# Plain transposes for four of six RMS norms, the reciprocal root applied at the evictions, and most low halves on VectorE

### What is the reference?

```python
def rms_norm(x, g):
    y = xf * lax.rsqrt(jnp.mean(xf * xf, axis=-1, keepdims=True) + EPS)
    return (y * g).astype(x.dtype)
...
h = rmsnorm(x, norm_ffn_g)              # norm 1, first block
...                                     # x = x + (silu(h @ gate) * (h @ up)) @ w_ffn_out; x = rmsnorm(x, final_norm_g)
h = rms_norm(x, pre_mix_g)              # norm 2
z = h @ w_in                            # za (gelu), q, k, v (MoBA attention), zc (GLU, 31-tap conv)
x = x + rms_norm(concat(ya, yb, yc) @ w_out, post_mix_g)
h = rms_norm(x, pre_x_g)                # norm 4
m = rms_norm(mem, mem_g)                # norm 3
x = x + rms_norm(memory_cross_attention(h, m, w_xq, w_xkv, w_xo), post_x_g)
h = rms_norm(x, pre_ffn_g)              # norm 5
f = jnp.square(jax.nn.relu(h @ w_ff1)) @ w_ff2
x = x + rms_norm(f, post_ffn_g)
```

### Which lines change?

Norms 1, 2, 4 and 5 turn the raw x by transposes, without waiting for its root; `ones` times `diag` (`rep_made`) then spreads the root along the partitions into a bank, ScalarE copies it to `rep`, and the evictions of the products multiply by it (token-wise outputs by the `rstd` column). Norm 5 needs none: the root goes as its square into the last post norm (`inv`). For norms 2 and 4 the transposes and `rep_made` are put between the two groups of a product. The evictions of q, k and the cross attention's q move from ScalarE to VectorE. GpSimd keeps odd low halves only in the products from zc to kv2; all others are VectorE's.

```diff
+        pool_groups = {g for key in ("zc", "q2", "k2", "za", "v2", ("kv", 1), ("kv", 2)) for g, _ in chunks[key]}
+
         def by_pool(g):
 
-            return g % 2 == 1 and g != 1
+            return g % 2 == 1 and g in pool_groups
...
+                r = rstd[:, 2 * k + t:2 * k + t + 1]
+                if k == POST + 2:
+                    pool.tensor_tensor(r, v, neg_half[:, 0:1], ALU.pow).then_inc(sem.pool_step, 1)
+                    pool.wait_ge(sem.pool_step, me.step())
+                    pool.tensor_tensor(r, r, inv[:, t:t + 1], ALU.mult).then_inc(sem.rstd, 1)
+                else:
+                    pool.tensor_tensor(r, v, neg_half[:, 0:1], ALU.pow).then_inc(sem.rstd, 1)
+                me.seen("rstd")
...
+            def ffn_scale():
+
+                for t in range(TT):
+                    r, a, b = rstd[:, 10 + t:11 + t], inv[:, t:t + 1], inv[:, TT + t:TT + t + 1]
+                    pool.wait_ge(sem.rstd, me.counts["rstd"] - TT + 1 + t)
+                    pool.tensor_tensor(a, r, r, ALU.mult).then_inc(sem.pool_step, 1)
+                    pool.wait_ge(sem.pool_step, me.step())
+                    pool.tensor_scalar(b, a, 1 / math.sqrt(D), None, ALU.mult).then_inc(sem.ffn_scale, 1)
...
-                if n != 3:
-                    act.wait_ge(sem.w_used, me.used)
                 for q in range(4):
+                    if n == 1:
+                        act.wait_ge(sem.w_used, me.used - 2 if q < 2 else me.used)
+                    elif n != 3 and q == 0:
+                        act.wait_ge(sem.w_used, me.used - (n in (2, 4)))
...
+            def rep_out():
+                act.wait_ge(sem.rep_made, me.seen("rep_made"))
+                f(rep[:, :], bank[4][:, 0:T], ACT.Copy).then_inc(sem.rep_out, 1)
...
-                act.wait_ge(sem.w_used, me.used)
-                b0, _ = me.pair()
-                f(h_act, b0[:, :], ACT.Tanh, scale=0.5).then_inc(sem.hid_t, 1)
+                act.wait_ge(sem.hid_g, me.seen("hid_g"))
+                f(h_act, h_tmp, ACT.Tanh, scale=0.5).then_inc(sem.hid_t, 1)
...
-                copy_pair(zg[:, 0, :], zg[:, 1, :], sem.za_in, 1.0, ACT.Gelu)
+                act.wait_ge(sem.w_used, me.used)
+                for t, b in enumerate(me.pair()):
+                    f(zg[:, t, :], b[:, :], ACT.Gelu, scale=rstd[:, 4 + t:5 + t]).then_inc(sem.za_in, 1)
...
+            def rep_wait():
+                dve.wait_ge(sem.rep_out, me.seen("rep_out"))
+
+            def scaled_in(dst, done, scale):
+
+                dve.wait_ge(sem.w_used, me.used)
+                for d, b in zip(dst, me.pair()):
+                    stt(d, in2(b[:, :]), scale, rep_2(), MUL, MUL).then_inc(done, 1)
...
-                        tt(o, bank[4 + 2 * t + c][:, :], o, ADD).then_inc(sem.x_ready, 1)
+                        stt(o, bank[4 + 2 * t + c][:, :], rstd[:, 2 + t:3 + t], o, MUL, ADD).then_inc(sem.x_ready, 1)
 
             def hidden1(c):
+                dve.wait_ge(sem.w_used, me.used)
+                b0, b1 = me.pair()
+                tt(in2(h_tmp), in2(b0[:, :]), rep_2(), MUL).then_inc(sem.hid_g, 1)
                 dve.wait_ge(sem.hid_t, me.seen("hid_t"))
-                b0, b1 = me.pair()
-                stt(h_tmp, h_act, 1.0, b0[:, :], ADD, MUL).then_inc(sem.dve_step, 1)
+                stt(h_tmp, h_act, 1.0, h_tmp, ADD, MUL).then_inc(sem.dve_step, 1)
...
+                rep_wait()
+                b0, b1 = me.pair()
+                tt(in2(cs), in2(b1[:, :]), rep_2(), MUL).then_inc(sem.zc_g, 1)
+                tt(in2(cx), in2(b0[:, :]), rep_2(), MUL).then_inc(sem.zc_in, 1)
+                dve.wait_ge(sem.zc_in, me.seen("zc_in"))
                 dve.wait_ge(sem.zc_t, me.seen("zc_t"))
 
-                stt(glu[:, :, DW_TAPS - 1:], in2(cs), 1.0, in2(me.pair()[0][:, :]), ADD, MUL).then_inc(sem.zc_in, 1)
-                dve.wait_ge(sem.zc_in, me.seen("zc_in"))
+                stt(glu[:, :, DW_TAPS - 1:], in2(cs), 1.0, in2(cx), ADD, MUL).then_inc(sem.dve_step, 1)
+                dve.wait_ge(sem.dve_step, me.step())
...
-            norm_diag(1)
             split_low(me.used + LEAD)
             norm_split(1)
+            norm_diag(1)
...
-            norm_diag(2)
             ahead_of(("kv", 0), "C")
             norm_split(2)
+            norm_diag(2)
             ahead_of("zc", "C")
             zc_in()
             ahead_of("q2", "C")
             conv_dw(0, 8)
+            scaled_in((q2[:, 0:2, :], q2[:, 2:4, :]), sem.qk2_in, 0.125)
             ahead_of("k2", "C")
             conv_dw(8, 17)
+            scaled_in((k2[:, 0:2, :], k2[:, 2:4, :]), sem.qk2_in, 1.0)
...
-            norm_diag(4)
             ahead_of(("kv", 3), "T")
             norm_split(4)
-            for c in range(2):
-                ahead_of(("xq", c), "C")
-            for i in range(2):
-                x_max(i)
-                x_norm(i)
+            norm_diag(4)
+            ahead_of(("xq", 0), "C")
+            rep_wait()
+            scaled_in((x_q[:, 0:2, :], x_q[:, 2:4, :]), sem.xq_in, 1 / 16)
+            ahead_of_half(("xq", 1), 0)
+            x_max(0)
+            x_norm(0)
+            ahead_of_half(("xq", 1), 1)
+            scaled_in((x_q[:, 4:6, :], x_q[:, 6:8, :]), sem.xq_in, 1 / 16)
...
+            def turn_x(t, kts, last):
+
+                for kt in kts:
+                    o = (kt % 2) * T + t * P
+                    ins = turn(bank[4 + kt // 2][:, o:o + P], x[:, t, kt * P:(kt + 1) * P])
+                    if last and kt % 2:
+                        ins.then_inc(sem.turned, 1)
+
+            def turn_top():
+
+                pe.wait_ge(sem.x_ready, 2)
+                for q in range(2):
+                    turn_x(0, (2 * q, 2 * q + 1), False)
+                    turn_x(1, (2 * q, 2 * q + 1), True)
+
+            def turn_bottom():
+                for t in range(TT):
+                    pe.wait_ge(sem.x_ready, 3 + t)
+                    turn_x(t, range(4, KD), t == 1)
+
+            def turn_all(ready):
+                for t in range(TT):
+                    pe.wait_ge(sem.x_ready, ready + 1 + t)
+                    turn_x(t, range(KD), t == 1)
+
+            def rep_made():
+                for t in range(TT):
+                    pe.wait_ge(sem.diag, me.seen("diag"))
+                    ins = mm(bank[4][:, t * P:(t + 1) * P], ones[:, :], diag[:, t, :], start=t == 0)
+                ins.then_inc(sem.rep_made, 1)
...
-                products(("wo_bottom", c), "T", kt0=4, fresh=c == 0, tile0=c == 1, first=False)
-            norm()
+                products(("wo_bottom", c), "T", kt0=4, fresh=c == 0, tile0=c == 1, first=False,
+                         mid=turn_top if c == 1 else None)
+            turn_bottom()
...
-            products(("kv", 0), "C", is_mem=True)
-            norm()
-            products("zc", "C", fresh=True)
+            products(("kv", 0), "C", is_mem=True, between=lambda: turn_all(8))
+            products("zc", "C", fresh=True, between=rep_made)
...
-            products(("kv", 3), "T", is_mem=True)
-            norm()
-            products(("xq", 0), "C", fresh=True)
+            products(("kv", 3), "T", is_mem=True, between=lambda: turn_all(10))
+            products(("xq", 0), "C", fresh=True, between=rep_made)
...
             keep_warm(WARM[1])
-            norm()
+            turn_all(12)
```

More of the change, by code:

```diff
@@ L137, in __init__ @@
         self.gn_z = new("gn_z")
+        self.ffn_scale = new("ffn_scale")
         self.hid_a = new("hid_a")
+        self.hid_g = new("hid_g")
         self.hid_h = new("hid_h")
@@ L191, in __init__ @@
         self.qk_in = new("qk_in")
+        self.rep_made = new("rep_made")
+        self.rep_out = new("rep_out")
         self.row_in = new("row_in")
@@ L237, in __init__ @@
         self.za_in = new("za_in")
+        self.zc_g = new("zc_g")
         self.zc_in = new("zc_in")
@@ L275, in two_blocks @@
         neg_half = sb("neg_half", [P, 4])
+        ones = sb("ones", [P, P])
+        rep = sb("rep", [P, T])
+        inv = sb("inv", [P, 2 * TT])
         sums = sb("sums", [P, TT, 2])
@@ L412, in f32, with rep_2 @@
             return ap.bitcast(F32)
+        def rep_2():
+            return rep[:, :].unsqueeze(1).broadcast_to([P, 2, T])
         def in2(ap):
@@ L512, in rsqrt @@
                 pool.wait_ge(sem.pool_step, me.step())
-                pool.tensor_tensor(rstd[:, 2 * k + t:2 * k + t + 1], v, neg_half[:, 0:1], ALU.pow)\
-                    .then_inc(sem.rstd, 1)
+                r = rstd[:, 2 * k + t:2 * k + t + 1]
[6 more added lines that the diff above has]
+                me.seen("rstd")
             def setup():
@@ L524, in constants @@
             def constants():
+                pool.memset(ones[:, :], 1.0).then_inc(sem.pool_step, 1)
+                pool.wait_ge(sem.pool_step, me.step())
                 pool.memset(gate_w[0], 0.0)
@@ L599, in post_norm, with ahead_of @@
                     rsqrt(POST + i, t, True)
[L601 to L608, removed]
```

(80 more changed lines are left out.)

### Where does the old version spend its time?

The page is one execution under the profiler, slowest core; times in us unless marked ns, Lnnn a source line. Parts: engine busy times, 40 slices in busy tenths (PEclk is TensorE's granted clock), DMA queues, the critical chain, the costliest instruction groups (busy, mean ns, idle before and its releaser), DMA issues.

```text
span 811.4 us, 11618 instructions
## 1 busy us (share of the span) xinstructions
PE 780.1 (96%) x4979; PEld 705.6 (87%) x4979; DVE 392.6 (48%) x472; ACT 383.4 (47%) x460; POOL 324.6 (40%) x135
## 2 busy tenths in 40 slices
PE   8999999889999999999999988999998999999996
PEld 8989778768899999999999877789987999999995
DVE  5435954476434433344448999443335333332332
ACT  6376457443543434434464373646445444344441
POOL 2333426364334344343653422264224433444333
PEclk9999999999999999999999999999999999999998
DMA  8465363444355565655664444344414565455441
GB/s 291 114 228 185 104 238 128 153 156 156 119 194 179 177 215 165 199 172 176 210 205 173 156 138 156 121 163 176 156 55 130 195 213 191 163 175 201 164 151 52
DMA packets 73651, 135.73 MB, mean 167 GB/s; under 512 B 4330, under 2 KB 28800, under 8 KB 73600
## 3 DMA queue, kind: packets, MB, share of 16 engines
q1 hardware_dynamic: 71792, 130.80, 48.2%
q10 hardware_dynamic: 1808, 4.19, 1.6%
HBM read 133.93 MB, written 1.05 MB: 166 GB/s over the span
## 4 chain that ended last, share of the span: by engine, by line
PE 79%; DVE 14%; ACT 3%; issue 2%; DMA 1%; POOL 0%; POOLq 0%; ACTq 0%; DVEq 0%
PE bank L1690 79%; DVE arena L1238 5%; DVE low L1167 3%; ACT arena L684 1%; ACT high L684 1%; DVE arena L1316 1%; DMA raw<-in_w_in_dram 1%; DVE diag L1208 1%; DVE xn L1367 1%; PE bank L1772 0%; DVE arena L1455 0%; ACT act_h L684 0%; DVE act_l L1216 0%; DVE arena L1312 0%; DVE neg_max L1460 0%
## 5 line engine op out<-in xcount | busy, mean ns | idle before, releaser
L501 POOL TENSOR_TENSOR low<-raw,high 128x2048 fp32r<-128x2048 f32 (+1 forms) x61 | 285.5, 4680 | 421.8 <-ACT high L684 421.8
L684 ACT ACTIVATE high<-raw 128x2048 fp32r<-128x2048 f32 (+1 forms) x124 | 234.1, 1900 | 157.4 <-PE bank L1690 153.6
L1690 PE MATMUL bank<-act_h,low 128*128 128x256 f32 x864 | 245.3, 284 | 3.0 <-DVE act_l L1216 3.0
L1690 PE MATMUL bank<-act_l,high 128*128 128x256 f32 x864 | 244.5, 283 | 0.0
L1690 PE MATMUL bank<-act_h,high 128*128 128x256 f32 x864 | 244.5, 283 | 0.0
L1167 DVE TENSOR_TENSOR low<-raw,high 128x2048 fp32r<-128x2048 f32 (+1 forms) x63 | 157.3, 2498 | 137.7 <-ACT high L684 137.6
L1690 PEld LDWEIGHTS bank<-act_h,low 128*128 128x128 f32 x864 | 165.7, 192 | 4.3 <-issue 3.6
L1690 PEld LDWEIGHTS bank<-act_l,high 128*128 128x128 f32 x864 | 165.8, 192 | 0.6
L1690 PEld LDWEIGHTS bank<-act_h,high 128*128 128x128 f32 x864 | 165.8, 192 | 0.0
L684 ACT ACTIVATE arena<-bank 128x512 f32<-128x512 f32 (+3 forms) x110 | 56.9, 565 | 147.9 <-PE bank L1690 146.5
L1690 PE MATMUL bank<-high,act_l 128*128 128x512 f32 (+1 forms) x264 | 103.9, 394 | 4.2 <-DVE low L1167 3.0
(11 more groups left out here) (166 smaller groups left out, 642.4 us busy)
## 6 DMA issues: line engine op xcount, KB each, us to landing
raw<-in_w_ff_dram SPq DMA_DIRECT2D x32, 1024.0 KB, 5.1
raw<-in_w_in_dram SPq DMA_DIRECT2D x30, 1024.0 KB, 5.1
raw<-in_w_ffn_in_dram SPq DMA_DIRECT2D x44, 512.0 KB, 4.8
raw<-in_w_ffn_out_dram SPq DMA_DIRECT2D x11, 1024.0 KB, 5.0
raw<-in_w_xkv_dram SPq DMA_DIRECT2D x8, 1024.0 KB, 5.2
raw<-in_w_o_dram SPq DMA_DIRECT2D x4, 1024.0 KB, 5.0
raw<-in_w_out_dram SPq DMA_DIRECT2D x4, 1024.0 KB, 5.1
raw<-in_w_xq_dram SPq DMA_DIRECT2D x4, 1024.0 KB, 5.1
```

The lines of the kernel that those rows point to most:

```text
L501: pool.tensor_tensor(part(low, g), part(raw, g), f32(part(high, g)), ALU.subtract)\
L684: return act.activation(dst, src, func, **k)
L1690: return pe.matmul(dst, lhs, rhs, start=start, stop=stop, skip_group_check=loose)
```

### What were the times without the change?

| what | value |
|---|---|
| profiled execution, its time / its span | 813.1 us / 811.4 us |
| PE busy | 780.1 us (96%) |
| DVE / ACT / POOL busy | 392.6 us (48%) / 383.4 us (47%) / 324.6 us (40%) |
| low halves, POOL | 61, mean 4680 ns |
| low halves, DVE | 63, mean 2498 ns, median 2292, longest 6674 |
| a product of a norm, `bank<-diag,x` | norm 4: 32 recorded in 3.73 us |
| transposes `bank<-ident,...` of 128x128 (L1772), in the chain | 4 in 0.67 us, 6 in 0.66 us |
| window 428 to 515 us (products of block 2's mixers) | PE busy 81.48 of 87.00 us, DVE 76.36 |
| granted clock, windows 452 to 490 / 490 to 500 / 500 to 515 us | 1.00 / 0.97 / 0.90 |
| norm 2 and norm 4, from end of the product before to the first product after | about 411.8 to 416.15, 549.88 to 554.27 us |
| last x of norms 2 and 4 written by DVE | 406.2 and 546.1 us |
| first groups of products kv0 and kv3 end about | 406.2 and 544.4 us |

### What happened to the run time?

Run time went up by 1.2%.

The kernel after takes 823.30 us (median of 4 runs, 821.47 to 823.85), the kernel before 813.44 us in the same comparison (4 runs, 811.42 to 814.05). The ratio is 1.0119, with a 95% interval of 1.0099 to 1.0139: the change made the kernel 9.9 us slower. The profiled execution after has a span of 821.5 us, against 811.4.

The account below looks back on a forecast made before the run. It took TensorE, busy 780 of 811 us, as the bound, with VectorE the limit in block 2's mixers. Terms -1.3 - 2.6 - 0.4 + 2.1 - 1.7 - 2.1 + 0.4 = -5.6 us gave 808.4 us, range 802.0 to 814.5.

Parts of the forecast that it names:

- The later slack absorbs most of it: Block 2's mixers: later slack takes up most of TensorE's some 8 us standstill at k2, leaving 2.1 us net loss.
- The stall at k2: Block 2's mixers: k2's eviction comes behind VectorE's convolution, TensorE stands still some 8 us, and the clock may fall.
- the net loss of block 2's mixers: Block 2's mixers, with the earlier start, no wait at the group mean and norm 2's gain: 2.1 us slower.
- the 3 that the prediction gave it: Block 2's mixers: VectorE gets a multiply before the tanh and four scaled evictions, about 3 us.
- The seams: Norms 1, 2, 4 and 5: transposes replace 3.98 us of `diag` products, winning 1.3, 1.6, 1.7 and 2.1 us.
- The low halves: Block 1: the 6.60 us low half, at 2.3 us, ends TensorE's 2.6 us wait; another 0.4 us is won elsewhere.
- 4.3 forecast with norm 1's share: Up to FFN 1: 1.3 us at norm 1, 2.6 us and 0.4 us from low halves in the first block.
- The rival in the prediction: Block 2: k2's stall is not absorbed, VectorE comes late for the branches too; about 818 us; chance of slower 0.15.

### Why was the prediction wrong?

It forecast 808.4 us with 0.76 for faster; the kernel after takes 823.3 and is slower by 9.9 us. The main cause is two orders in in-order queues, both in the mixers of block 2. GpSimd's masks, which wait for a load, came to stand ahead of a low half that TensorE needed; with them moved behind it the kernel took 816.1 us, 7.2 less. And the eviction of k2, the product that gives k, came to stand behind VectorE's convolution; with it placed seven taps earlier the kernel took 819.1 us, 4.2 less. With both it took 810.9, 12.4 less, and less than before the change. Smaller losses are the clock behind the transposes, which a run shows, and VectorE's added work in the same mixers, which is argued.

- **The masks: not in the sum at all.** The prediction counted what each engine gets more of, and GpSimd got less. It did not ask what in GpSimd's program had stood ahead of the masks. Taking out of it the loop over the groups of kv0, the memory's product ahead of the mixers, moved the low half for zc, their first product, from 411.93 us, ahead of the masks, to 415.69, behind them; TensorE waited 5.4 us and lost 2.2 more to a clock of 0.50.
- **"The later slack absorbs most of it": the step that failed.** The stall at k2 was foreseen, about 8 us; it measured 10.1. But the prediction let VectorE run on meanwhile, and set the net loss of block 2's mixers, norm 2's gain included, at 2.1 us; it measured 13.7, of which the masks are 7.2 by their own run. The stall came back to VectorE: TensorE's late group held ScalarE's `high` (idle 16.9 us), the exponentials stood behind it, and VectorE waited 5.7 us for them. From the end of zc to the group mean the stage took 79.6 us instead of 71.2: VectorE was busy 3.2 us more, about the 3 that the prediction gave it, and idle 5.1 us more, which it had at nothing. With the eviction seven taps earlier and the same work on every engine, the stage took 76.0 us and VectorE's idle time was as before the change. So 3.6 us of the stage's loss were the order. The other 4.7 us stayed, with VectorE busy 73.2 of 76.0 us; that they are its load is argued, as no run took the load away.
- **The seams: mechanism right, return cut by the clock.** The transposes no longer wait for the root, and that was to win 1.3, 1.6, 1.7 and 2.1 us at norms 1, 2, 4 and 5. Between the same two products before and after, the traces show 1.26 us at norm 1 (22.60 and 21.34 us over the last 72 products ahead of it), 2.65 at norm 2 (15.90 and 13.25 us from the first product of kv0), 2.62 at norm 4 (15.27 and 12.65 us from the first product of kv3, another product of the memory) and 2.16 at norm 5 (8.62 and 6.46 us from the products of the identity that stand ahead of it in both kernels). The forecasts for norms 2 and 4 had charged 0.5 each for spreading the root, which falls later, inside the next product. Sixteen transposes took the estimated 1.9 us. But in the kernel before the granted clock kept 1.00 across norms 1 and 5, where TensorE multiplied x by `diag`; in the kernel after it was 0.57 to 0.58 from 206 to 210 us, behind norm 1, and 0.50 from 634 to 636 us, behind norm 5. FFN 2, whose products are unchanged, took 181.0 us from its first product to its last instead of 179.6: 1.4 us, most of norm 5's gain. Eight idle products behind the transposes of each of the two norms kept the clock at 1.00 and won 2.7 us on top of the two mended orders (808.2 against 810.9). The Trainium skill, TensorE: Matmul & The Clock Gate, Part 4, says that a transpose does not count as busy for the clock in the way a product does. The runs fit that and do not isolate it: behind the same transposes the clock fell with a wait of 1.99 us and kept 1.00 with one of 1.34 us, in the kernel with the odd low halves back on GpSimd.
- **The low halves: the gain came, but from another row.** The prediction took the low half of 6.60 us beside GpSimd's work for the one that makes TensorE wait 2.6 us. TensorE waited 0.4 us for that one; the 2.6 us were a wait at 102.56 us for a low half of 2.29 us, late because a VectorE step ahead of it took 5.07 us beside GpSimd's low half, and 0.69 us without. Both waits went. With them went a slow clock that the sum did not have: in the output product of block 1 it had been 0.51 and 0.63 from 182 to 186 us, and is 1.00 now, so that 24 products take 5.7 us instead of 7.1. FFN 1 starts 6.8 us earlier in the two traces (4.3 forecast with norm 1's share), and with the odd low halves back on GpSimd 5.4 us later again (212.06 us for 206.62). What was not forecast is the cost behind the group mean: one low half of 2.29 us ahead of the spatial gate makes TensorE wait 2.4 us for it; with the odd low halves back on GpSimd that wait is gone.
- **The rival in the prediction was the right story with too small a price.** It named the unabsorbed stall and gave 818 us, outside the range that the prediction gave; with the masks' 7.2 us, which it did not name, one comes past 823.

### What carries over to other kernels?

Where every engine runs in order, taking work off an engine is also a change of order: look at what the removed call had put ahead of what follows it, and whether that now waits for a load. When an eviction moves to a busier engine, look where the instruction stands in that engine's program, and follow the stall it makes through every other engine back to the first, before counting any slack. And when real products at a seam are replaced by transposes or by nothing, read the granted clock behind the seam, as the gain can be lost there.

### What did the runs show of the hardware?

- Idle products paid: at the seam of norm 5, eight f32 products of 128x128, recorded as 16 pieces in 1.95 us, did not delay the next product (it starts 3.08 us behind the start of the last transposes either way, and the wait falls from 1.99 to 0.20 us) and kept the clock at 1.00 instead of 0.50 and 0.65 in the two windows of 2 us behind them.
- The same transposes with a wait of 1.34 us behind them left the clock at 1.00, and with 1.99 us it fell to 0.50.
- GpSimd's mask over 128x512 took 2.54 us where it began 0.26 us behind a VectorE low half of 2.29 us, and 0.65 us when moved behind GpSimd's low halves; whether the low half is the reason was not tested.
- VectorE's tap pair takes 0.89 us alone and about 5.1 us where it meets GpSimd's low half of 4.6 to 5.4 us. The chain of the kernel after shows both:

```profile
448.59 5.12 DVE arena L1242 x2
453.73 0.89 DVE arena L1242 x2
```

GpSimd's low half ran from 447.62 to 453.02. The Trainium skill, GPSIMD Engine Reference, Specifications, says that GpSimd shares its SBUF interfaces with VectorE and that they contend when a VectorE instruction has two SBUF inputs, as a tap has; the trace agrees. With only seven low halves left on GpSimd, VectorE's 117 took 2275 ns in the mean and 2721 at the longest; before, beside 61 on GpSimd, its 63 took 2498 ns and up to 6674.
